# Layer two's mixer rescheduled, products of constants ahead of the gather, and the expert loads reordered in a two-layer block

## The chip, the cores and the metric

The kernel runs on one core of a Trainium2 chip. The metric is device time in microseconds, the median of three runs. One further execution was taken with the profiler; all rows below come from it.

## The reference, cut to what matters

Two layers over 256 tokens of x and 256 tokens of a context, 1024 wide. Each layer modulates its normed input, projects it, runs three mixers side by side (attention over 8 heads, a bidirectional state-space scan in chunks of 128, a long convolution called hyena) and projects their joined, normed outputs back. In the last layer only x's 256 tokens are wanted. Layer 0 then has a dense feed-forward stage, layer 1 a mixture of 8 experts of which each token uses 2.

```
for i in range(DEPTH):            # 2 layers, D = 1024
    hx, hc = modulated(rms_norm(x)), modulated(rms_norm(ctx))
    # q, k, v, z, xbc, dt, hy = split(h @ w_in)
    y = concat(rms_norm(attention(q, k, v)),             # 512 columns
               rms_norm(ssd(xbc, dt) * silu(z)),         # 256
               group_rms_norm(hyena(hy)))                # 256
    x = x + gate * (y @ w_out)                           # and ctx, in layer 0
    h = modulated(rms_norm(x))
    x = x + gate * (swiglu(h) if i == 0 else moe_swiglu(h))

def moe_swiglu(h):                # EXPERT_DIM = 2816, 8 experts, top 2
    top_v, top_i = top_k(h @ router, 2)
    combine = sum(one_hot(top_i) * softmax(top_v))
    return sum(combine[:, e] * swiglu(h, wg[e], wu[e], wd[e]) for e in range(8))
```

## The kernel before, in words

Each engine has its own program, written out in order; engines meet at semaphores. TensorE (PE) writes its results into PSUM banks of two rings: VectorE (DVE) empties the three banks of ring V, ScalarE (ACT) those of ring S. A product opens a bank (`open`, which waits until the ring's oldest bank is emptied) and closes it. So an engine that is late in emptying its ring stops TensorE at its next `open`. SyncE's queue (SP) issues nearly all loads, in its program's order: a wait there holds every load behind it.

Layer 0. `start_modulation` multiplies the conditioning vector with the tiles of w_ada (`ada_products`, L582), builds hyena's filters (`filter_stage`, L557 to L563) and turns the normed input into features by TensorE transposes (`to_features`, L626). `first_projections` follows: xbc, kvz, q and hy products (L546), mixed with the steps of the scan: `ssd_scores` (L880, two halves, each in a bank of ring V), `ssd_grams` (L888), `ssd_outputs` (L899, L905). `attention(0)` runs 32 units of (block, head), one per iteration: scores (L821), transposes of the probabilities (L831), products with v (L844); hyena's transforms (L942, L943) and the scan's rest hang on fixed iterations, listed in the tables HY_FWD, HY_SPEC, HY_INV, HY_NORM. `turn_y` turns the joined y of a block (L626), X_TURNS names its iterations, X_QUARTERS those of the output products. The dense stage (L1147, L1160) comes next and keeps TensorE busy from 466 to 938 us.

Layer 1. `second_projections` does q, `kvz_block` (L643, with the 8 columns of dt in L644), xbc, hy for all blocks that are needed. `attention(1)` has 16 units; in its first iterations VectorE also convolves hyena's six channels (L2166 on), weighs and takes the scan's states. `y_ready` tells that a block's y is complete (L2120 and L2130 are where VectorE goes on from there). `output(1)` turns both blocks, makes four products of 8 k-tiles with w_out (L546), and turns the normed result. `route` makes the router's logits, turns the features back to tokens (L994), and counts tokens per expert (L1001 to L1005). `gather` collects the first expert's tokens with a matrix of zeros and ones (L1015).

Experts. Each expert works 96 or 64 rows in `expert_job` through six steps of up to 512 of the 2816 hidden columns: `hidden` (L1035, L1042), a transpose (L1073), `down` (L1091, L1098), and `L1132` for the scatter to tokens. The weights of a step (6.29 MB: w_gate and w_up in two halves of rows each, and w_down) go to one of MSLOTS = 3 slots. SP loads them in order (`rows_loads` L1362, `down_loads` L1372) and waits ahead of each for the product that frees the slot (`upper_used`, `gu_full`, `down_used`). The first loads wait until layer 1's last output product is done.

## Time and profile before

| | us |
|---|---|
| runs | 1900.08, 1903.09, 1904.02 |
| median | 1903.09 |
| the profiled execution | 1905.59 |
| its span, first to last instruction | 1903.8 |
| TensorE busy | 1791.8 |
| VectorE busy | 551.0 |
| ScalarE busy | 257.3 |
| mean granted TensorE clock | 0.958 |

The span is the time from the first to the last instruction; 1.8 us of the execution lie around it. Busy time is summed over instructions, so a matmul that runs at half the clock counts double. The granted clock is 1.0 where TensorE ran at 2.4 GHz and 0.5 at 1.2 GHz. A row of a timeline gives the start, the time until the group's end, engine, line, operation, output and inputs, how many instructions, and in brackets how long the engine stood idle before it and whose end released it.

### The profile page before, as it was taken

To read this page: it belongs to the slowest core of one execution; us is meant where nothing else is said; L and a number is where in the kernel's file an instruction comes from. 1 tells how busy PE (TensorE), PEld (TensorE's weight loads), DVE (VectorE), ACT (ScalarE), POOL (GpSimd) and SP (SyncE) were. 2 spreads that over 40 slices of the span, in tenths; PEclk is the share of its full clock that TensorE was granted. 3 is DMA by queue.
4 is the path that set the end of the run, shared out by engine and by line. 5 is a ranking of instruction groups with operands and counts; after the bars stand their busy time and mean duration, and the time that the engine had idled before them with its cause. 6 is when DMAs were issued, how large, how long until landed. Compare 5 with 4: busy or idle time off the path is not lost.

```text
span 1903.8 us, 21751 instructions
## 1 busy us (share of the span) xinstructions
PE 1791.8 (94%) x9206; PEld 998.0 (52%) x9206; DVE 551.0 (29%) x1367; ACT 257.3 (14%) x592; POOL 32.9 (2%) x44
## 2 busy tenths in 40 slices
PE   5999799788999999999999978999999989998997
PEld 2454454564777777777656555444434333443442
DVE  2206566553332244210223862222010110101012
ACT  1221133222000000000022321101101000110010
POOL 0001000000000000000010000000000000000000
PEclk7999889899999999999999788899999989999999
DMA  9221242133755578553302013999999999999997
GB/s 335 106 77 62 104 177 88 45 105 117 236 200 198 166 263 298 202 177 100 122 34 78 1 43 126 394 388 394 390 393 388 387 394 390 393 386 393 387 394 262
DMA packets 227089, 437.46 MB, mean 230 GB/s; under 512 B 9640, under 2 KB 79656, under 8 KB 226856
## 3 DMA queue, kind: packets, MB, share of 16 engines
q1 hardware_dynamic: 226984, 435.99, 63.3%
q8 instruction: 75, 1.23, 0.3%
q14 instruction: 30, 0.25, 0.0%
HBM read 434.92 MB, written 1.05 MB: 229 GB/s over the span
## 4 chain that ended last, share of the span: by engine, by line
PE 73%; SPq 16%; DVE 5%; DMA 3%; issue 2%; ACT 1%; POOL 0%; POOLq 0%; DVEq 0%; ACTq 0%
PE bank L1147 16%; SPq L1362 13%; PE bank L546 12%; PE bank L1160 8%; PE bank L1035 7%; PE bank L1091 4%; PE bank L1042 3%; PE bank L643 3%; SPq L1372 3%; DMA mem<-in_moe_w_down 2%; PE bank L821 2%; PE bank L1098 2%; PE bank L661 2%; PE bank L844 1%; PE bank L582 1%
## 5 line engine op out<-in xcount | busy, mean ns | idle before, releaser
L1035 PE MATMUL bank<-mem,X 128*64 128x512 f32 (+1 forms) x1536 | 318.9, 562 | 0.7 <-ACT X L1452 0.7
L1147 PE MATMUL bank<-mem 128*128 128x256 f32 x1408 | 313.2, 381 | 1.5 <-ACT mem L1452 1.5
L1147 PEld LDWEIGHTS bank<-mem 128*128 128x128 f32 x1408 | 267.6, 191 | 50.8 <-issue 14.4
L546 PE MATMUL bank<-mem 128*128 128x512 f32 (+1 forms) x608 | 225.1, 528 | 3.1 <-ACT mem L1452 2.9
L1452 ACT ACTIVATE mem<-bank 128x512 f32<-128x512 f32 (+3 forms) x208 | 97.1, 481 | 750.8 <-PE bank L1147 446.6
L1035 PEld LDWEIGHTS bank<-mem,X 128*64 128x64 f32 x1536 | 104.5, 137 | 178.8 <-issue 170.4
L546 PEld LDWEIGHTS bank<-mem 128*128 128x128 f32 x608 | 116.5, 195 | 102.8 <-issue 94.3
L1757 DVE TENSOR_TENSOR GATE<-GATE,bank 128x256 f32<-128x256 f32 (+1 forms) x72 | 23.9, 359 | 483.0 <-ACT GATE L1452 483.0
L1160 PE MATMUL bank<-mem 128*128 128x512 f32 x352 | 158.1, 592 | 0.0
L1091 PE MATMUL bank<-mem,GATE 128*64 128x512 f32 x640 | 144.6, 594 | 1.0 <-DMA mem<-in_moe_w_down 1.0
L1452 ACT ACTIVATE GATE<-bank 128x256 f32<-128x256 f32 (+2 forms) x120 | 41.3, 372 | 534.4 <-PE bank L1035 372.7
L1160 PEld LDWEIGHTS bank<-mem 128*128 128x128 f32 x352 | 66.9, 190 | 65.8 <-issue 63.6
L1091 PEld LDWEIGHTS bank<-mem,GATE 128*64 128x64 f32 x640 | 45.2, 137 | 89.0 <-issue 86.7
L1042 PE MATMUL bank<-mem,X 128*32 128x256 f32 x1408 | 87.8, 380 | 0.0
L2470 DVE SCALAR_TENSOR_TENSOR Y<-mem,small,Y 128x512 f32<-128x512 f32 x112 | 84.1, 751 | 3.5
L1757 DVE TENSOR_TENSOR mem<-mem,bank 128x256 f32<-128x256 f32 (+1 forms) x64 | 27.5, 437 | 169.1 <-ACT mem L1452 160.8
L643 PE MATMUL bank<-mem 128*128 128x512 f32 x128 | 70.7, 645 | 1.9 <-ACT mem L1452 1.9
L1042 PEld LDWEIGHTS bank<-mem,X 128*32 128x32 f32 x1408 | 46.7, 110 | 47.4 <-issue 17.8
L1757 DVE TENSOR_TENSOR small<-bank,mem 128x8 f32<-128x8 f32 (+1 forms) x24 | 4.0, 166 | 187.3 <-PE bank L644 77.6
L821 PE MATMUL bank<-mem 64*128 64x512 f32 (+1 forms) x96 | 51.6, 622 | 1.7 <-DVE small L2087 0.6
L1415 POOL TENSOR_TENSOR small<-small 128x1 f32<-128x1 f32 (+4 forms) x30 | 31.9, 1065 | 1142.2 <-DVE small L1754 1142.1
L1757 DVE TENSOR_TENSOR mem<-mem 128x512 f32<-128x512 f32 (+3 forms) x88 | 46.9, 548 | 1.5
(231 smaller groups left out, 1404.6 us busy)
## 6 DMA issues: line engine op xcount, KB each, us to landing
mem<-in_moe_w_gate SPq DMA_DIRECT2D x80, 1024.0 KB, 15.1
mem<-in_moe_w_up SPq DMA_DIRECT2D x80, 1024.0 KB, 14.8
mem<-in_moe_w_down SPq DMA_DIRECT2D x40, 2048.0 KB, 16.6
mem<-in_w_ada SPq DMA_DIRECT2D x24, 1024.0 KB, 5.9
mem<-in_w_ada SPq DMA_DIRECT2D x10, 2048.0 KB, 8.1
mem<-in_ffn_w_gate SPq DMA_DIRECT2D x20, 1024.0 KB, 5.5
mem<-in_ffn_w_up SPq DMA_DIRECT2D x20, 1024.0 KB, 8.1
mem<-in_ffn_w_down SPq DMA_DIRECT2D x20, 1024.0 KB, 10.0
```

The costliest lines, as they stand in the source:

```text
L546: last = mm(o, lhsT(k), rhs(k), start=(k == 0), stop=(k == KD - 1))
L643: last = mm(o[:, :], ht[:, k, b * P:b * P + P], w[:, k, :], start=k == 0, stop=k == KD - 1)
L821: V.close(mm(o[:, 0:hi - lo], qt[64 * g:64 * g + 64, j, b * P:b * P + P], kt[64 * g:64 * g + 64, lo:hi]))
L1035: last = mm(o[64 * h:64 * h + 64, 0:n], xe[:, k, 0:64], gu[:, k, :, n // 2 * h:n // 2 * h + n // 2], start=k == 0, stop=k == KD - 1)
L1042: last = mm(bank[3][32 * q:32 * q + 32, 0:2 * P], xe[:, k, 64:ROWS], gu[:, k, :, P * q:P * q + P], start=k == 0, stop=k == KD - 1)
L1091: last = mm(bank[half][64 * half:64 * half + 64, :], mat[s][:, at64:at64 + 64], w, **ends(f))
L1147: last = mm(TILE_BANKS[n % 3][:, 256 * w:256 * w + 256], gu[:, k, w, f * P:f * P + P], ht[:, k, 256 * J:256 * J + 256], k == 0, k == KD - 1)
L1160: last = mm(bank[2 * b + half][:, :], at[n % 2][:, b * P:b * P + P], dn[:, f, half * 512:half * 512 + 512], s == 0 and f == 0, s == STEPS - 1)
L1362: sp.dma_start(mgu[i][:, k0:k0 + 4, x, 0:n], w[k0 * P:(k0 + 4) * P, lo:lo + n].rearrange("(k p) f -> p k f", p=P)).then_inc((upper_in, low ...
L1452: return nc.scalar.activation(o, i, func, **kw)
L1757: return v.tensor_tensor(o, a, b, op)
L2470: ins = v.scalar_tensor_tensor(out=a, in0=w, scalar=scale, in1=a, op0=ALU.mult, op1=ALU.add)
```

## The change

It has seven parts.

1. Layer 0's start: TensorE turns the first halves of the features (`turn_half`) around the fourth tile of the modulation, not behind it; the scales are computed in halves; filter stage 2 goes behind the features on TensorE and VectorE; ScalarE takes the features of blocks 0 and 1 ahead of the last modulation sums.
2. `first_projections`: `hy_product(3)` goes ahead of `ssd_scores(2)`, and `hy_product(4)` ahead of `ssd_scores(3)`.
3. `attention(0)`: block 1's hyena norm at iteration 19, not 18; the turns of y at 20 and 22, not 19 and 20; VectorE tells `y_ready` earlier within its iteration.
4. `second_projections`: context blocks without z (256 columns, not 512), the last xbc channel for x alone; the state products between the hy products 3 to 5. VectorE does the keys, four convolutions, the weighings, states and carry here, not in the attention loop.
5. `attention(1)`: the transforms of hyena start at iterations 3 and 9 (7 and 12 before), norms at 13 and 14 (16 and 17), the scan's scores, grams, outputs and norm at 0 to 7 (4 to 9). Block 0's y is turned inside the loop at 15.
6. `output(1)`, `route`: the first product goes ahead of block 1's turn; block 0's normed result is turned inside the last product; the logits are made for each block by itself; the features go to another place (`hx`); sizes and softmax weights go behind the gather's matrix. Five products of constants, whose results nobody reads, stand at four places.
7. Expert loads: SLOT_OF = [1, 0, 2]; step 0 is loaded as soon as both y are told, parts of steps 1 and 2 after the second and the fourth output product, the third down tile after x is complete. From the fourth step on the order and the waits are as they were.

The core of the diff:

```diff
+SLOT_OF = [1, 0, 2]
...
-        HY_FWD = [[(7, 8), (12, 13)], [(7, 8), (12, 13)]]
-        HY_SPEC = [[(8, 9), (13, 14)], [(8, 9), (13, 14)]]
-        HY_INV = [[(10, 11), (15, 16)], [(10, 11), (15, 16)]]
-        HY_NORM = [[17, 18], [16, 17]]
+        HY_CONV = [{i: [i] for i in range(6)}, {0: [4], 1: [5]}]
+        HY_TURN = [{i + 1: [i] for i in range(6)}, {0: [0, 1], 1: [2, 3], 2: [4, 5]}]
+        HY_FWD = [[(7, 8), (12, 13)], [(3, 4), (9, 10)]]
+        HY_SPEC = [[(8, 9), (13, 14)], [(4, 5), (10, 11)]]
+        HY_INV = [[(10, 11), (15, 16)], [(7, 8), (12, 13)]]
+        HY_NORM = [[17, 19], [13, 14]]
-        X_TURNS = {19: 0, 20: 1}
+        Y_TURNS = [{20: 0, 22: 1}, {15: 0}]
-        SCAN_STATES, SCAN_SEG, SCAN_GRAM, SCAN_OUT, SCAN_NORM = [0, 1, 2, 3], [4, 6], [5, 7], [6, 8], 9
+        SCAN_SEG, SCAN_GRAM, SCAN_OUT, SCAN_NORM = [0, 3], [1, 5], [2, 6], 7
...
                 filter_stage(0, 1)
+                ada_sums()
                 ada_products(0, 2)
                 ada_sums()
+                for b in range(2):
+                    c.hear(xn_ready)
+                    turn_half(b, 0, S)
+                ada_products(0, 3)
+                for b in range(2, NB):
+                    c.hear(xn_ready)
+                    turn_half(b, 0, S)
+                ada_sums()
+                for b in range(NB):
+                    turn_half(b, 1, V)
                 filter_stage(0, 2)
-                ada_products(0, 3)
-                ada_sums()
-                ada_sums()
...
-                    S.close(over_k(o[:, :], lambda k: w[:, k, ch * P:ch * P + P], lambda k: ht[:, k, :]))
+                    n = NTOK if layer == 0 or ch < 3 else SEQ
+                    S.close(over_k(o[:, 0:n], lambda k: w[:, k, ch * P:ch * P + P], lambda k: ht[:, k, 0:n]))
...
+                n = 512 if b in blocks_out(layer) else 256
                 for k in range(KD):
-                    last = mm(o[:, :], ht[:, k, b * P:b * P + P], w[:, k, :], start=k == 0, stop=k == KD - 1)
+                    last = mm(o[:, 0:n], ht[:, k, b * P:b * P + P], w[:, k, 0:n], start=k == 0, stop=k == KD - 1)
...
                 ssd_grams(layer, 1)
-                ssd_scores(layer, 2)
                 w = tile(384)
                 hy_product(layer, w, 3)
                 g_last = len(tile_done)
                 tile_done.append(None)
+                ssd_scores(layer, 2)
                 ada_products(0, LATE_TILES[1])
                 ada_sums()
                 ssd_outputs(layer, 1)
                 ssd_grams(layer, 2)
+                hy_product(layer, w, 4)
                 ssd_scores(layer, 3)
-                hy_product(layer, w, 4)
...
-                for ch in range(3, 6):
-                    hy_product(1, w, ch)
+                states(1, 0)
+                hy_product(1, w, 3)
+                states(1, 1)
+                hy_product(1, w, 4)
+                states(1, 2)
+                hy_product(1, w, 5)
+                states(1, 3)
...
+            def last_product(w):
+
+                pe.wait_ge(a_free, turned_y[1][0])
+                pe.wait_ge(v_free, turned_y[1][1])
+                lower, upper, o = S.open(), V.open(), V.open()
+                featured[0] = S.n, V.n - 1
+                for k in range(KD):
+                    if k == 6:
+                        c.hear(xn_ready)
+                        for r, turned_to, k0 in ((S, lower, 0), (V, upper, 4)):
+                            for q in range(4):
+                                lo = (k0 + q) * P
+                                last = nc.tensor.transpose(turned_to[:, q * P:q * P + P], xn[:, 0, lo:lo + P], ident)
+                            r.close(last)
+                    last = mm(o[:, :], ht[:, k, P:2 * P], w[:, k, :], start=k == 0, stop=k == KD - 1)
+                V.close(last)
+                tile_ends(V)
...
-                turn_y(0)
-                turn_y(1)
                 w0 = tile(512)
                 product(w0, 0)
+                turn_y(1)
                 product(w0, 1)
                 w1 = tile(512)
                 product(w1, 0)
-                product(w1, 1)
-                to_features(xn, [0, 1], xn_ready)
+                last_product(w1)
+                logits(0)
+                c.hear(o_free)
+                constants_times(2)
+                to_features(xn, [1], xn_ready)
+                featured[1] = S.n, V.n
+                constants_times(1)
+                logits(1)
+
+            def constants_times(n):
+
+                for _ in range(n):
+                    mm(bank[6][:, :], ident, const_b[:, 0:512])
...
                         S.close(last)
-                marks["h_turned"] = S.n
+                constants_times(1)
                 c.hear(sel_ready)
...
                     route()
-                    c.hear(o_free, 2)
+                    c.hear(o_free)
+                    constants_times(1)
                     gather(0)
+                    V.drained()
...
-                sp.wait_ge(*tile_done[own[-1][0]])
                 if layer == 0:
+                    sp.wait_ge(*tile_done[own[-1][0]])
...
+                        if e == 0:
+                            rows_loads(0, 0, 0, wg, wu)
+                            rows_loads(0, 0, 1, wg, wu)
+                            down_loads(0, 0, wd)
+                            sp.wait_ge(*tile_done[own[-2][0]])
+                            rows_loads(0, 1, 0, wg, wu)
+                            down_loads(0, 1, wd)
+                            rows_loads(0, 2, 0, wg, wu)
+                            sp.wait_ge(*tile_done[own[-1][0]])
+                            rows_loads(0, 1, 1, wg, wu)
+                            rows_loads(0, 2, 1, wg, wu)
+                            sp.wait_ge(x_ready, NB + 2)
+                            down_loads(0, 2, wd)
+                        for s in range(MSLOTS if e == 0 else 0, MSTEPS):
...
+                take_keys()
+                dve.wait_ge(a_free, marks["xsb", 1])
+                for b in range(NB):
+                    weigh(1, b)
+                    convolve_hy(1, b)
+                    take_states(1, b)
+                carry_states(1)
...
                     build_gather(0, 0, 0.0)
+                    sizes_and_weights()
```

## Rows read from the trace of the kernel before

**Rows 1.** The page, part 4: the chain that ended last, shares of the span by engine.

```profile
PE 73%; SPq 16%; DVE 5%; DMA 3%; issue 2%; ACT 1%; POOL 0%; POOLq 0%; DVEq 0%; ACTq 0%
```

**Rows 2.** Busy time by stage, engine by engine, then granted clock, DMA share, GB/s.

```profile
187.00:246.20 59.20, 46.70 (x229) 26.87 (x230) 32.10 (x101) 6.70 (x11) 0.00 (x0) 0.86 0.36 127
...
1046.91:1142.20 95.29, 80.53 (x388) 55.52 (x388) 71.06 (x211) 30.14 (x70) 4.48 (x5) 0.84 0.06 22
...
1172.20:1201.41 29.21, 21.46 (x106) 20.60 (x105) 15.70 (x67) 7.84 (x17) 0.55 (x1) 0.59 1.00 360
1201.41:1300.10 98.69, 97.38 (x859) 41.23 (x859) 17.31 (x93) 8.62 (x22) 0.00 (x0) 1.00 1.05 391
...
1172.60:1885.30 712.70, 685.39 (x4840) 289.14 (x4838) 99.01 (x306) 67.55 (x175) 0.55 (x1) 0.97 1.04 389
```

**Rows 3.** The chain's pieces from expert 1 on: start, length, what.

```profile
1529.11 14.26 DMA mem<-in_moe_w_down
...
1635.76 3.77 PE bank L1015 x32
...
1885.29 5.39 PE bank L1091 x24
```

**Rows 4.** SP's queue from 1240 to 1322: waited for, us, times, longest.

```profile
SPq L1362 <- PE bank L1035: 25.4, 7, 5.9
```

**Rows 5.** Timeline of TensorE, first projection of layer 0: start, us, instruction, idle before.

```profile
54.15 2.41 PE L546 MATMUL bank<-mem 128*128 128x512 f32 x5 [2.86 <-ACT mem L1452]
```

**Rows 6.** Timeline of TensorE, end of layer 0's scan.

```profile
190.02 1.16 PE L880 MATMUL bank<-const_b,small 128*128 128x128 f32 x8 [0.89 <-DVE Y L1757]
197.94 2.07 PE L880 MATMUL bank<-mem,small 128*128 128x128 f32 x8 [6.76 <-DVE mem L1757]
199.80 8.59 PE L546 MATMUL bank<-mem 128*128 128x512 f32 x16
...
219.41 2.07 PE L880 MATMUL bank<-mem,small 128*128 128x128 f32 x8 [3.97 <-DVE mem L1757]
221.28 8.09 PE L546 MATMUL bank<-mem 128*128 128x512 f32 x16
...
234.02 7.13 PE L546 MATMUL bank<-mem 128*128 128x512 f32 x16
```

**Rows 7.** Timeline of TensorE, the turn of y in layer 0.

```profile
356.35 1.97 PE L626 MATMUL bank<-const_b,Y 128*128 128x128 f32 x8 [7.85 <-DVEq L2120]
```

**Rows 8.** Timeline of TensorE, layer 1's projections.

```profile
979.33 1.10 PE L643 MATMUL bank<-mem 128*128 128x512 f32 x2
...
980.41 1.10 PE L643 MATMUL bank<-mem 128*128 128x512 f32 x2
...
992.31 27.71 PE L546 MATMUL bank<-mem 128*128 128x512 f32 x64
...
1022.45 7.15 PE L546 MATMUL bank<-mem 128*128 128x256 f32 x32
```

**Rows 9.** Timeline of VectorE, first iterations of layer 1's attention.

```profile
1048.18 0.69 DVE L2087 CUSTOM_DVE_ANT_0 mem<-bank,mem 128x512 f32<-128x512 f32 x1 [11.74 <-PE bank L821]
...
1070.60 0.68 DVE L2087 CUSTOM_DVE_ANT_0 mem<-bank,mem 128x512 f32<-128x512 f32 x1
```

**Rows 10.** Timeline of TensorE, from the last attention product to layer 1's output.

```profile
1140.05 1.97 PE L626 MATMUL bank<-const_b,Y 128*128 128x128 f32 x8 [7.64 <-DVEq L2120]
1142.25 1.97 PE L626 MATMUL bank<-const_b,Y 128*128 128x128 f32 x8 [0.23 <-DVEq L2130]
1144.02 28.13 PE L546 MATMUL bank<-mem 128*128 128x512 f32 x64
```

**Rows 11.** Timeline of TensorE, from the norms to the first expert product.

```profile
1176.54 1.97 PE L626 MATMUL bank<-const_b,Y 128*128 128x128 f32 x8 [3.52 <-DVE Y L1821]
1180.01 6.97 PE L546 MATMUL bank<-small,mem 128*128 128x8 f32 x32 [1.51 <-ACT mem L1452]
...
1194.45 6.27 PE L1015 MATMUL bank<-GATE,Y 128*128 128x128 f32 x32 [2.04 <-DVE GATE L2313]
```

More of the change, by code:

```diff
@@ L911, in hyena @@
                 hyu_st = hyu.rearrange("p (s t) d -> p s t d", t=2)
-                if 1 <= i <= 6:
-                    ch = i - 1
+                for ch in HY_TURN[layer].get(i, []):
                     c.hear(hconv_ready)
@@ L923, in hyena @@
                             continue
-                        if m == 0 and order == 0:
+                        if m == 0:
                             pe.wait_ge(a_free, marks["hturned", layer, 5])
@@ L1207, in _ @@
                     start_modulation()
-                    to_features(xn, range(NB), xn_ready)
                     first_projections()
@@ L1467, in squares, with features @@
                     c.done()
-            def features(layer, blocks, wh):
+            def features(layer, blocks, wh, told=False):
                 coef = coefs[layer]
                 for b in blocks:
-                    if b == 0 or (layer == 1 and b == 2):
+                    if not told and (b == 0 or (layer == 1 and b == 2)):
                         c.hear(coef_ready)
@@ L1628, in hyena @@
                 nb, n = 2 * ns, SEQ * ns
-                if 1 <= i <= 6:
-                    ch = i - 1
+                for ch in HY_TURN[layer].get(i, []):
                     take_copy(hyu[:, 0:nb, ch * P:ch * P + P],
@@ L2076, in attention @@
                 c.done()
+            def attention(layer):
+                nb = len(blocks_out(layer))
+                if layer == 0:
+                    take_keys()
                 us = units(layer)
@@ L2099, in attention @@
                     for b in blocks_out(layer):
+                        if i == y_told_at(layer, b):
+                            dve.sem_inc(y_ready, 1)
+                    for b in blocks_out(layer):
                         if i == att_norm_at(layer, b):
@@ L2260, in output, with take_logits @@
                 normalize(layer, [0])
+                features(layer, [0], 2)
                 add_product(1, 512, 512, 1)
-                features(layer, [0], 2)
                 normalize(layer, [1])
+                take_logits(0)
                 features(layer, [1], 2)
+                take_logits(1)
+            route_bank = []
+            def take_logits(b):
+                o = V.take()
+                V.give(v.tensor_copy(logit[:, b, :], o[:, 0:NE]))
             def route():
-                o = V.take()
-                V.give(v.tensor_copy(logit, o[:, 0:16].rearrange("p (b e) -> p b e", b=2)))
                 c.done()
@@ L2284, in route, with sizes_and_weights @@
                 c.tell(tt(top[:, 2, :], top[:, 2, :], top[:, 0, :], ALU.subtract), act_asked)
+                o = V.take()
+                route_bank.append(o)
+                far = 1.0e4
+                link(v.tensor_scalar(pos, sel, -(1.0 + far), far, ALU.mult, ALU.add))
+                link(tt(pos, pos, o[:, 0:16].rearrange("p (b e) -> p b e", b=2), ALU.add))
+            def sizes_and_weights():
+                o = route_bank[0]
+                link(v.tensor_scalar(few, o[:, 16:24], 64.5, None, ALU.is_lt))
+                link(v.tensor_scalar(wide, few, -1.0, 1.0, ALU.mult, ALU.add))
+                v.tensor_scalar(over[:, 0, :], o[:, 16:24], ROWS + 0.5, None, ALU.is_gt)
+                V.give(v.tensor_scalar(over[:, 1, :], o[:, 16:24], ROWS + P + 0.5, None, ALU.is_gt))
+                c.done()
                 c.hear(act_did)
```

173 lines of the change are left out of this document (88 added, 85 removed).

## The prediction

> **What bounds the kernel now.** I began with the chain that ended last. It gives TensorE 73%, the waits of SP's queue 16% and VectorE 5% of the span [rows 1]. So I looked for the place where it passes from TensorE to the loads, with the busy times by stage. From the first expert's first product at 1201.41 us to the last landing the DMA share stays at 1.04 to 1.05 [rows 2]: the experts' weights move at 389 GB/s without a break over 712.70 us. Their volume is 389 x 712.7 = 277 MB. Inside that stretch TensorE is busy 97.38 of expert 0's 98.69 us, but the chain runs through loads afterwards: a 2 MB down tile landed 14.26 us after its issue at 1529.11, and the last products start only when the last tile lands at 1885.29 [rows 3]. Between 1240 and 1322 us SP waited 25.4 us for expert products to free the slots of rows alone [rows 4]. So **expert 0 is bound by TensorE, with three slots full ahead of it, and the other seven are bound by the transfers.** The end of the kernel hangs on the first expert product (call it T0, 1201.41): whatever moves T0 moves the slots' release and with it the transfers; what starts the transfers earlier without moving T0 meets full slots.
>
> Ahead of T0 the kernel is a chain of TensorE work with a few holes. I read them stage by stage: the holes at the scan of layer 0 [rows 6], at the turn of y in both layers [rows 7, 10], and from layer 1's output to the gather, where the granted clock was 0.59 for 29 us [rows 2].
>
> **Layer 0's start (reordered transposes, halved scales, filter stage 2 later).** The first projection waits 2.86 us for ScalarE's features at 54.15 [rows 5]. The change lets the transposes run beside tile 3 of the modulation, and ScalarE take two blocks before that tile's sums: at best the 2.86 us go. Against it, filter stage 2 now stands behind the features on TensorE and VectorE, ahead of the projection, and the tile that it follows still lands at the same time. I take +0.7 us, bounds -3 and +2.
>
> **Hyena products ahead of the scan's scores, layer 0.** At 197.94 TensorE waits 6.76 us for VectorE to free a bank of its ring, and at 219.41 another 3.97; each of the two scores has 0.89 before its first half [rows 6]. That is 12.5 us. The third and fourth hyena products (16 matmuls each) are now put in front of these waits. They took 8.59 and 8.09 us, slowed after the gaps; the fifth, behind no gap, took 7.13 [rows 6]. With 7.0 each, the product covers the 7.92 us between the two halves of the first score nearly whole: from 189.1 it ends at 196.1, and the second half waits 0.7 of 6.76. Nothing of VectorE's own order is moved, and its 32 us of work in this stretch of 59 [rows 2] leave it room. Gain: 12.5 - 0.9 left + (8.59 + 8.09 + 7.13 - 3 x 6.9) = 14.7, and about 1.5 more on the small products that run at half rate behind the gaps: **-16 us**. If the wait merely moves to the outputs behind it, half is left: bounds -8 and -17. The dense stage behind it is TensorE without a hole, so it passes this on whole.
>
> **Turns of y in layer 0.** TensorE waits 7.85 us at 356.35 [rows 7]. The turns are put off by one and two iterations, block 1's hyena norm by one, and VectorE says y ready ahead of its other work. Part of the hole closes, but the first output product now comes later in a loop that TensorE fills anyway, and the last quarters may hang out behind it. I take +1 us, bounds -5 and +4.
>
> **Layer 1's projections.** Of the context's blocks z, and of the last xbc channel the context half, are no longer computed. Each product stands in the trace as two matmuls. A step of the kvz block (two of 512 columns and two of 8) takes 1.08 us, from 979.33 to 980.41 [rows 8]; of 8 columns one costs 6.97 / 32 = 0.22 [rows 11], which is the pace of the weight load, and at 256 columns I take the same. So 0.88 in place of 1.08 in 16 steps, -3.2, with -7 as the bound if the small ones hide. The xbc half saves half of a fourth of 27.71 [rows 8], 3.5. Four state products move in (3.4 us as they stand in the loop now) and wait some 1.7 for VectorE's first weighing. The loop so starts 1.6 us earlier (bounds +1 and -7).
>
> **Layer 1's attention loop.** In its first four iterations VectorE runs each score's statistics with a convolution (1.4 us), a weighing (0.75) and a state copy, then 3.6 us of carry: from the first score at 1048.18 to the fifth at 1070.60 are 22.4 us [rows 9]. All of these but the statistics go to the projection phase, where VectorE sat idle 11.74 us ahead of that first score. Left in the loop are 77 us of TensorE work (80.53 less the states) and some 57 of VectorE's 71 [rows 2]. I walked the iterations with the new stage numbers: the last attention product ends 76.4 us after the loop's start, not 85.5. Behind it VectorE now has the attention norm alone, for hyena's norms have moved from iterations 16 and 17 to 13 and 14: of the 7.64 and the second wait up to 1142.25 [rows 10] some 4 us remain, not 9.8. With the 1.6 of before, y of block 1 is there 1.6 + 9.1 + 5.9 = **16.6 us earlier**, bounds -8 and -22. The clock carries this sum: the loop ran at a granted 0.84 (between the levels 1.2 and 2.4 GHz), and 77 us of work at that clock are 65 at full clock.
>
> **Output, norms, logits, gather.** The 64 products take 28.13 us [rows 10]. Block 0's first 16 run before y of block 1 is there, its turn comes between them, and the other block's transposes ride inside the last product: the last product ends 19 us earlier, so 2.4 are new here. From there to T0 are 29.4 us now: two waits of 3.5 and 1.5, logits at 6.97, a gather of 6.27 [rows 11], which takes 3.77 in a later expert [rows 3]. After: half of the logits run beside block 1's norm, the softmax weights go behind the gather's matrix, and the five products of constants (two matmuls of 512 columns each, 2 x 28.13 / 64 = 0.88, together 4.4) stand in waits, of which some 2 us are still path. If they hold the clock, the gather comes to 3.8 and the tail to about 24: -5.5. If they don't, the gather stays 2.5 us longer. The row at issue is the clock of 0.59 at 21.46 us of busy in 29.21. Bounds -1 and -9. The Trainium skill ("TensorE: Matmul & The Clock Gate", section "Why this matters for your kernels") says to leave no idle gap between bursts of matmuls, as the rate falls back to half; the slowed gather behind these waits agrees, and by that rule alone the constants would give 2.5 us here.
>
> Layer 1 together: -16.6 - 2.4 - 5.5 = **-24.5**. Layer 0 gives 0.7 - 16 + 1 = -14.3. **T0 comes at about 1162.6, 38.8 earlier.**
>
> **The loads.** The first step goes to slot 1 as soon as both y are ready, 46 us before the place where the stream starts now (in that frame), the rest behind the output products. Three slots hold 18.9 MB, 48.5 us at 389 GB/s: all have landed before T0, where now only (1201.4 - 1172.6) x 0.389 = 11.2 MB have. But expert 0 is bound by TensorE (34.6 MB in 98.69 us, 351 GB/s), and at its end 49.6 MB have landed now, 15.0 ahead of use. The cap is 18.9 less what is under way (2 to 4 MB). So the head start is worth 0 to 1.9 MB, 0 to 5 us: I take **-2.5**. SP's new waits (product ends, the norm's reading) stand ahead of loads that all end before T0, with 24 us from the last product to it against 16 for the 6.3 MB that are left.
>
> **Sum.** -14.3 - 24.5 - 2.5 = -41.3. The profiled execution took 1905.59 (span 1903.8), so 1864.3; the median of the runs is 2.5 lower: **1861.8 us**.
>
> **Rivals.**
> 1. The head start counts in full (10%). Then the stream's end goes back by its whole lead: issue at 1112, 712.7 us of transfer to 1825, 18.5 from the last landing to the span's end (1903.8 - 1885.29) [rows 2, 3], so 1843.5 of span and, in the frame of the median, 1843. For it: in all 50-us stretches the share is the same 1.04, so nothing shows that the cap costs transfer. Against it: SP's 25.4 us of waiting for slots in expert 0 [rows 4]. The Trainium skill ("DMA: Bandwidth & Descriptors", section "Rules for kernel authors") says to issue early and wait late; what this trace shows against it is the slots.
> 2. Layer 1's loop is bound by VectorE's order, not by its amount (17%). Then the moved work shortens only the tail: -6 in place of -16.6, and the sum some -31: 1872.
> 3. The scan's wait moves to the outputs (8%): -8 in place of -16, so 1870; with rival 2, 1880.
> 4. Slower (3%): with the states and convolutions gone and waits between thin products, TensorE falls to 1.2 GHz for the whole loop of layer 1. Its 65 us of work at full clock become 130, against a stage of 95.3: T0 gains 14.3 + 8 and loses 35, and the kernel is some 12 us longer, 1915. It decides from a granted clock of about 0.55 in the loop, where it was 0.84 [rows 2].
> 5. The shortened work isn't on the path (2%), no change.
>
> **How the numbers follow.** Forecast 60%, rivals 10, 17, 8, 3 and 2. The forecast's own range by its bounds (the independent terms taken together) is 1853 to 1871. For 8 in 10 the range takes in rivals 2 and 3, singly and together, and reaches toward rival 1: 1845 to 1880. About 0.2% (4 us) is what a measurement of this kernel tells from no change; faster 0.95, same 0.02, slower 0.03.
>
> **What would show it.** In the profile after: no wait over 1 us at the scores of blocks 2 and 3, and the dense stage starting at about 452, not 466; layer 1's loop some 76 us long up to the last attention product; the gather in 3.8 us and a clock near 1 from the output to T0; T0 at 1163; the DMA share low just ahead of T0, SP waiting longer for TensorE in expert 0, and 389 GB/s from expert 1 on. The sum is wrong if the clock in layer 1's loop falls, if the scores still wait, or if the stream's end moves by far more or less than T0.

## The result, and the profile after

The changed kernel takes 1884.76 us (median of four runs, 1884.22 to 1887.98) against 1903.55 before: a ratio of 0.9906, interval 0.9892 to 0.992. Run again beside other kernels it took 1879.28 us (1872.41 to 1887.01), 0.9877 (0.986 to 0.9894). The forecast was 1861.8 us, range 1845 to 1880. So the kernel is faster by 19 to 25 us, about 1%, and not by 41. The profiled execution has a span of 1882.4 us; the page's first line, its row of the granted clock and its chain by engine, which answers to [rows 1]:

```profile
span 1882.4 us, 21773 instructions
...
PEclk8999989889999999999979789999999989998999
...
PE 86%; DVE 5%; SPq 3%; DMA 3%; issue 1%; ACT 1%; POOL 0%; POOLq 0%; DVEq 0%; ACTq 0%
```

The chain now runs through TensorE for 86%, and SP's queue is down from 16% to 3%: in this chain the loads no longer set the end, though the DMA share stays at 1.04 from expert 1 on. The mean clock, however, is 0.957, and was 0.958. By stage (busy time of PE, PEld, DVE, ACT, POOL with counts, then granted clock, DMA share, GB/s), the changed kernel:

```profile
187.00:229.67 42.67, 41.82 (x229) 24.24 (x229) 31.95 (x101) 6.25 (x11) 0.00 (x0) 1.00 0.49 175
229.67:456.10 226.43, 204.81 (x826) 120.62 (x826) 119.95 (x293) 66.27 (x158) 9.05 (x11) 0.89 0.26 90
...
963.44:982.90 19.46, 19.46 (x64) 16.77 (x65) 3.51 (x7) 0.42 (x2) 4.39 (x2) 0.53 0.00 0
1040.46:1130.94 90.48, 82.57 (x381) 59.36 (x381) 58.98 (x181) 28.51 (x69) 3.38 (x4) 0.79 0.07 24
1161.97:1180.98 19.01, 16.27 (x109) 12.57 (x109) 10.77 (x44) 5.99 (x13) 0.54 (x1) 1.00 1.05 390
1180.98:1279.65 98.67, 97.36 (x859) 41.41 (x859) 20.95 (x113) 8.62 (x22) 0.00 (x0) 1.00 0.91 327
1279.65:1866.00 586.35, 570.23 (x3893) 229.18 (x3891) 66.56 (x147) 51.01 (x136) 0.00 (x0) 0.98 1.04 389
```

And three stretches of the kernel before that answer to the second, third and fourth of them:

```profile
246.06:466.02 219.96, 197.25 (x826) 116.40 (x826) 119.95 (x293) 66.27 (x158) 9.17 (x11) 0.92 0.27 92
973.33:992.31 18.98, 18.98 (x65) 10.50 (x65) 3.51 (x7) 0.38 (x1) 4.39 (x2) 0.91 0.00 0
1046.91:1132.41 85.50, 78.56 (x380) 53.95 (x380) 63.95 (x193) 29.55 (x69) 1.36 (x2) 0.86 0.00 1
```

The scan's stage is full now (clock 1.00). But three others run at a lower clock than before: from the scan to the dense stage 0.89 against 0.92, the context's kvz blocks 0.53 against 0.91, and layer 1's loop 0.79 against 0.86. Against them stands the tail from the last output product to the first expert product, 0.59 before [rows 2] and 1.00 now.

Step by step, in the order of the forecast's sum, with the second profiled execution of the same kernel beside it (span 1870.5 us). Each number is a difference of stage lengths, after less before:

| step | forecast | first profile | second profile |
|---|---|---|---|
| start and scan of layer 0 | -15.3 | -16.4 | -14.4 |
| attention 0 and output, up to the dense stage or layer 1's q | +1 | +6.5 | -0.9 |
| layer 1's projections (108.39 before) | -1.6 | +3.4 | -3.2 |
| layer 1's loop, to the last attention product (85.5 before) | -9.1 | +5.0 | +5.1 |
| from there to the last output product (39.6) | -8.3 | -8.5 | -8.5 |
| from there to the first expert product, T0 (29.4) | -5.5 | -10.4 | -10.4 |
| T0 to the end (702.4): the loads | -2.5 | -1.0 | -0.9 |
| sum | -41.3 | -21.4 | -33.3 |

**The scan** did what the forecast said. From the product ahead of it (at 185.03 before, 185.07 and 187.02 in the two profiles) to its end it is 16.4 us shorter in both, so the start took 0.0 and +2.0. The timeline of TensorE in the changed kernel, answering to [rows 6]: the third hyena product first, at full rate, and of the 6.76 us 0.85 are left.

```profile
189.10 7.13 PE L556 MATMUL bank<-mem 128*128 128x512 f32 x16
196.07 1.05 PE L910 MATMUL bank<-const_b,small 128*128 128x128 f32 x8
197.97 1.16 PE L910 MATMUL bank<-mem,small 128*128 128x128 f32 x8 [0.85 <-DVE mem L1830]
...
211.93 1.06 PE L910 MATMUL bank<-mem,small 128*128 128x128 f32 x8
```

**The turn of y in layer 0** answers to [rows 7]. The 7.85 us ahead of it are 0.85, but the first output product behind it waits 4.24 and runs at half rate (6.59 us where the next ones take 3.72):

```profile
337.00 1.97 PE L652 MATMUL bank<-const_b,Y 128*128 128x128 f32 x8 [0.85 <-DVEq L2191]
...
347.63 6.59 PE L556 MATMUL bank<-mem 128*128 128x256 f32 x16 [4.24 <-DVE mem L2224]
```

**The context's kvz blocks** answer to [rows 8]. In the first profile the narrow step takes 1.28 us from 966.26 on, more than the wide one did (1.08):

```profile
963.44 0.67 PE L671 MATMUL bank<-mem 128*128 128x256 f32 x2 [1.91 <-ACT mem L1521]
...
966.26 1.20 PE L671 MATMUL bank<-mem 128*128 128x256 f32 x2
967.26 0.43 PE L672 MATMUL bank<-mem 128*128 128x8 f32 x2
```

In the second profile of the very same kernel it takes 0.66:

```profile
964.26 0.68 PE L671 MATMUL bank<-mem 128*128 128x256 f32 x2
...
964.92 0.68 PE L671 MATMUL bank<-mem 128*128 128x256 f32 x2
```

**The loop.** The same score product takes 2.07 us at one place and 1.12 at another, and a wait of 1.94 us stands at the second fall. The clock is down three times, some 9, 37 and 67 us after the loop's start and for 13.7, 10.2 and 13.7 us, at the same places in both profiles. The rows show a slow and a full score product, the wait at the second fall and the one ahead of the third:

```profile
1057.18 2.07 PE L852 MATMUL bank<-mem 64*128 64x512 f32 x2
...
1070.51 1.12 PE L852 MATMUL bank<-mem 64*128 64x512 f32 x2
...
1077.70 1.55 PE L929 MATMUL bank<-X,mem 64*128 64x128 f32 x8 [1.94 <-DVE mem L1830]
...
1106.76 0.66 PE L861 MATMUL bank<-const_b,mem 128*128 128x128 f32 x4 [2.02 <-ACT mem L1521]
```

**From the loop to T0** answers to [rows 10, 11]: the wait for block 1's y is hidden behind the first product, the logits stand apart, and the gather takes 3.84 in place of 6.27.

```profile
1130.94 7.08 PE L556 MATMUL bank<-mem 128*128 128x512 f32 x16
...
1140.31 13.97 PE L556 MATMUL bank<-mem 128*128 128x512 f32 x32 [1.41 <-issue]
...
1169.14 1.92 PE L556 MATMUL bank<-small,GATE 128*128 128x8 f32 x16 [0.80 <-DVE GATE L1914]
...
1176.41 3.84 PE L1074 MATMUL bank<-GATE,Y 128*128 128x128 f32 x32 [0.24 <-DVE GATE L2420]
1180.98 3.65 PE L1094 MATMUL bank<-mem,X 128*64 128x512 f32 x16 [0.73 <-issue]
```

**The loads.** SP's waits for TensorE in expert 0, from 1180.98 to 1300, answer to [rows 4]: slots are full. For the products of 64 rows (L1094) SP waits 39.2 us and for those of 32 rows (L1101) 40.3; in the 119 us from T0 on the kernel before had 26.8 and 11.2. The moved volume per time in expert 0 falls from 391 [rows 2] to 327 GB/s (the windows above), and is 389 again from expert 1 on. From the chain, answering to [rows 3], two waits for a down tile are left, and the last products no longer wait for one:

```profile
SPq L1420 <- PE bank L1101: 40.3, 6, 14.1
SPq L1420 <- PE bank L1094: 39.2, 10, 5.9
```

```profile
1507.56 14.27 DMA mem<-in_moe_w_down
...
1685.43 13.82 DMA mem<-in_moe_w_down
...
1863.79 5.33 PE bank L1150 x24
```

### The profile page after: what moved, and what is told of

The parts are those of the page before. It is cut to its first block, busy times and chain, and to the rows that moved or that the text cites. A ratio compares the mean times of both kernels' runs of the same rounds, so it can differ in the third digit from the quotient of the medians.

```text
span 1882.4 us, 21773 instructions
## 1 busy us (share of the span) xinstructions
PE 1792.6 (95%) x9216; PEld 1003.8 (53%) x9216; DVE 550.4 (29%) x1370; ACT 255.5 (14%) x592; POOL 32.3 (2%) x44
## 3 DMA queue, kind: packets, MB, share of 16 engines
HBM read 434.92 MB, written 1.05 MB: 232 GB/s over the span
## 4 chain that ended last, share of the span: by engine, by line
PE 86%; DVE 5%; SPq 3%; DMA 3%; issue 1%; ACT 1%; POOL 0%; POOLq 0%; DVEq 0%; ACTq 0%
PE bank L1206 16%; PE bank L1094 15%; PE bank L556 11%; PE bank L1219 8%; PE bank L1150 7%; PE bank L1101 5%; PE bank L671 3%; SPq L1420 3%; PE bank L1157 2%; PE bank L852 2%; PE bank L689 2%; DMA mem<-in_moe_w_down 1%; PE bank L592 1%; PE bank L874 1%; DVE mem L1830 1%; PE bank L1191 1%
## 5 line engine op out<-in xcount | busy, mean ns | idle before, releaser
L1094 PE MATMUL bank<-mem,X 128*64 128x512 f32 (+1 forms) x1536 | 320.4, 564 | 0.7 <-issue 0.7
L556 PE MATMUL bank<-mem 128*128 128x512 f32 (+1 forms) x592 | 218.5, 526 | 8.0 <-DVE mem L2224 4.2
L1094 PEld LDWEIGHTS bank<-mem,X 128*64 128x64 f32 x1536 | 105.2, 138 | 179.7 <-issue 172.3
L1219 PE MATMUL bank<-mem 128*128 128x512 f32 x352 | 158.1, 592 | 0.0
L1101 PE MATMUL bank<-mem,X 128*32 128x256 f32 x1408 | 87.8, 380 | 0.0
L671 PE MATMUL bank<-mem 128*128 128x512 f32 (+1 forms) x128 | 70.1, 642 | 1.9 <-ACT mem L1521 1.9
L1101 PEld LDWEIGHTS bank<-mem,X 128*32 128x32 f32 x1408 | 46.7, 110 | 47.4 <-issue 17.8
L1521 ACT ACTIVATE mem<-mem,small 128x512 f32<-128x512 f32 (+1 forms) x48 | 31.2, 650 | 126.4 <-DVE small L2181 126.4
```

The costliest lines, as they stand in the source:

```text
L556: last = mm(o, lhsT(k), rhs(k), start=(k == 0), stop=(k == KD - 1))
L671: last = mm(o[:, 0:n], ht[:, k, b * P:b * P + P], w[:, k, 0:n], start=k == 0, stop=k == KD - 1)
L1094: last = mm(o[64 * h:64 * h + 64, 0:n], xe[:, k, 0:64], gu[:, k, :, n // 2 * h:n // 2 * h + n // 2], start=k == 0, stop=k == KD - 1)
L1101: last = mm(bank[3][32 * q:32 * q + 32, 0:2 * P], xe[:, k, 64:ROWS], gu[:, k, :, P * q:P * q + P], start=k == 0, stop=k == KD - 1)
L1219: last = mm(bank[2 * b + half][:, :], at[n % 2][:, b * P:b * P + P], dn[:, f, half * 512:half * 512 + 512], s == 0 and f == 0, s == STEPS - 1)
L1521: return nc.scalar.activation(o, i, func, **kw)
```

## The experiments

The theory after the result: **the clock took it back.** TensorE's work was cut and reordered as planned, but in the loop, in the kvz blocks and around layer 0's attention TensorE ran at 1.2 GHz for longer than before, where the rebuilt order leaves short waits between thin products. The runs below test whether a held clock gives the time back; whether the waits or the thinness of the products bring a fall, no run separates. Rivals: the loop is bound by VectorE's order (rival 2 of the prediction); narrower work is simply worth less than I took; the loads' head start hides or shows more than I took. Stage lengths below are read from each run's profile: layer 1's projections / loop / loop's end to T0 / T0 to the end.

| kernel | us (median) | ratio to before | projections | loop | to T0 | to the end |
|---|---|---|---|---|---|---|
| before | 1903.55 | 1 | 108.4 | 85.5 | 69.0 | 702.4 |
| changed | 1884.76 | 0.9906 (0.9892 to 0.992) | 111.8 | 90.5 | 50.0 | 701.4 |
| changed, again | 1879.28 | 0.9877 (0.986 to 0.9894) | 105.2 | 90.6 | 50.0 | 701.5 |
| no_constants | 1885.7 | 0.9915 (0.9899 to 0.9931) | 111.8 | 90.6 | 57.1 | 701.2 |
| kvz_wide | 1882.53 | 0.99 (0.9883 to 0.9917) | 112.0 | 90.6 | 50.0 | 701.4 |
| kvz_const | 1881.97 | 0.9879 (0.9865 to 0.9894) | 105.3 | 90.3 | 51.7 | 703.6 |
| scores_first | 1896.32 | 0.9962 (0.9948 to 0.9976) | 111.8 | 90.7 | 50.1 | 701.2 |
| loop_const | 1864.43 | 0.9791 (0.9778 to 0.9805) | 111.8 | 76.0 | 54.2 | 702.2 |
| loads_late | 1889.49 | 0.9927 (0.9913 to 0.994) | 105.2 | 89.6 | 51.0 | 711.9 |
| hold_all | 1850.49 | 0.9716 (0.9703 to 0.973) | 105.3 | 75.6 | 51.4 | 701.4 |
| hold_old_turns | 1855.01 | 0.9744 (0.9727 to 0.9761) | 105.3 | 76.0 | 54.2 | 701.9 |
| hold_start | 1848.71 | 0.9714 (0.9695 to 0.9733) | 105.3 | 75.4 | 51.7 | 701.1 |
| hold_kvz_wide | 1860.08 | 0.977 (0.9754 to 0.9785) | 110.4 | 75.3 | 51.5 | 701.7 |
| before_hold | 1900.74 | 0.9986 (0.9975 to 0.9997) | 110.2 | 83.1 | 65.4 | 704.7 |

Totals of one program spread by up to 15 us (the changed kernel took 1872 to 1887 on one chip), and its two profiles differ in where the clock falls in layer 0 and the kvz blocks, so a few us are read from the stage, not from the total.

**no_constants**: the five products out.

```diff
-                for _ in range(n):
+                for _ in range(0):
                     mm(bank[6][:, :], ident, const_b[:, 0:512])
```

> The changed kernel without its five products of constants. Theory (the products hold TensorE's clock from the output to the gather): the last product to the first expert product takes 19.0 us with them at a granted clock of 1.00; without them a good part of that stretch falls to 1.2 GHz, the gather takes 6.3 us in place of 3.8, and T0 comes 5 to 8 us later: 1890 to 1893 us. Rival (they only cost their own 5.1 us of TensorE, some 3 of it on the path): 1881 to 1882 us.

The total, 1885.7, lies between the two expected ranges and can't be told from the changed kernel's. The stage can: from the loop's end to T0 57.1 us and not 50.0, and from the last product on at a granted 0.61 and not 1.00. The timeline of TensorE, second logits and gather:

```profile
1164.60 3.55 PE L556 MATMUL bank<-small,GATE 128*128 128x8 f32 x16 [1.66 <-DVE GATE L1914]
...
1175.33 6.50 PE L1074 MATMUL bank<-GATE,Y 128*128 128x128 f32 x32 [1.28 <-DVE GATE L2420]
```

The gather takes 6.50 where it takes 3.84 with the constants. So they bring 7 us in their stage, while this execution's layer 0 happened to end 5.6 us sooner than that of the changed kernel's first profile.

**kvz_wide** and **kvz_const**: the context's blocks wide again; and two products of constants behind the wait ahead of them.

```diff
-                n = 512 if b in blocks_out(layer) else 256
+                n = 512
```

```diff
                 V.drained()
+                constants_times(2)
                 kvz_block(1, w, 2)
```

> The context's kvz blocks of layer 1 are made 512 columns wide again (z is computed and thrown away); the rest as changed. Theory (the narrow products run at a granted 1.2 GHz, 19.5 us from 963.4 to 982.9, and so save nothing): at 512 columns the clock comes back after some 3.4 us as in the kernel before, the two blocks take 18 to 19 us, and the xbc products start at full clock: 1883 to 1885 us. Rival (less work is less time, the clock falls whatever the width): 16 steps grow by 0.2 us at full or more at half clock, 1888 us or more.

> Two products of constants more, in the 1.9 us in which TensorE waits for ScalarE's features ahead of the context's first narrow kvz block. Theory (the idle wait is what takes the clock down): the two blocks run at full clock, 16 steps of 0.88 us, 14 us in place of 19.5, and the xbc products start at full clock: 1878 to 1880 us. Rival (the narrow pairs of 256 and 8 columns can't hold the clock themselves): the fall comes within the block all the same, 1883 to 1885 us.

Wide again, the projections take 112.0 us, about as much as the narrow ones' 111.8 (the two blocks 19.0, as expected): the narrowing saved nothing while the clock was down. With two products ahead the projections take 105.3 in all four kernels that have them (kvz_const, hold_all, hold_old_turns, hold_start), though these products start only behind the wait, from 965.79 on in kvz_const, and cost 2.8 us themselves. Without them the changed order shows 111.8 four times and 105.2 twice, in one profile each. The totals, 1882.53 and 1881.97, miss their expected ranges by 0.5 and 2 us, their intervals overlap, and they decide nothing.

**scores_first**: the two hyena products behind the scores again.

```diff
+                ssd_scores(layer, 2)
                 w = tile(384)
                 hy_product(layer, w, 3)
...
-                ssd_scores(layer, 2)
...
+                ssd_scores(layer, 3)
                 hy_product(layer, w, 4)
-                ssd_scores(layer, 3)
```

> Only the order of the hyena products and the scan's scores in layer 0's first projections is put back: scores of blocks 2 and 3 first, hyena products 3 and 4 behind them. Theory (this reorder removed 12.5 us of waits and some half-rate work, but attention 0 lost 3.4 us of clock at its start to it): scan's end 14 to 15 us later, attention's start faster again, 1895 to 1898 us. Rival (the wait was only moved to the steps behind): 1885 to 1892 us.

The waits of 6.76 and 3.97 us are back, to the hundredth [rows 6], and the kernel is 11.6 us slower than in its first result, 17 slower than in its second:

```profile
200.18 2.08 PE L910 MATMUL bank<-mem,small 128*128 128x128 f32 x8 [6.76 <-DVE mem L1830]
...
221.79 2.08 PE L910 MATMUL bank<-mem,small 128*128 128x128 f32 x8 [3.97 <-DVE mem L1830]
```

From the product ahead of the scan (187.28) to the scan's end (248.50) it takes 61.2 us, against 44.6 in both profiles of the changed kernel. So the reorder is worth 16.6 us there, as forecast.

**loop_const**, with **after_again** (the changed kernel) beside it: seven products at four iterations of layer 1's loop: ahead of the second score, ahead of the scan's steps of iterations 1 and 6, behind the scores of 2 and 12.

```diff
+                    if layer == 1 and i == 1:
+                        constants_times(1, 7)
...
+                    if layer == 1 and i == 2:
+                        constants_times(1, 7)
+                    if layer == 1 and i == 12:
+                        c.hear(o_free)
+                        constants_times(2)
...
                     if layer == 1:
+                        if i in (1, 6):
+                            constants_times(1 if i == 1 else 2, 7)
                         scan(i)
```

> The changed kernel itself, as the yardstick on the chip of the three runs beside it. All theories: 1883 to 1887 us. In its trace the layer-0 stage from the scan's end to layer 1's first product varies with where TensorE's clock falls (691.5 and 699.1 us in runs with the same code), while layer 1's projections (111.8), its loop (90.5) and the stretch from the loop's end to the first expert product (50.0) repeat within 0.3 us.

> Seven products of constants at the places in layer 1's attention loop where TensorE waits just ahead of the three falls of its clock (iterations 1, 2, 6 and 12). Theory (the loop is TensorE's work at a granted 0.79, 37.5 of its 90.5 us at 1.2 GHz): the falls are put off or shortened, the loop takes 76 to 85 us, the kernel 6 to 14 us less. Rival (the loop is bound by the order of VectorE's work): the loop stays at 90 us or grows by the constants' 3 to 6 us, the kernel 1884 to 1891.

The loop's window in loop_const, columns as above:

```profile
1033.90:1109.93 76.03, 72.94 (x395) 50.51 (x395) 58.99 (x181) 28.29 (x69) 3.38 (x4) 0.99 0.08 28
```

90.6 us became 76.0 with more work in them: the clock is 0.99 and not 0.79, VectorE's work is the same 59 us. The rival falls, for nothing in VectorE's order was touched. Of the 14.6 us, 4.2 are lost again from the loop's end to T0 (54.2 for 50.0), where the clock now falls: the first output product takes 9.72 us there and 7.08 in the changed kernel.

```profile
1109.93 9.72 PE L556 MATMUL bank<-mem 128*128 128x512 f32 x16
```

What after_again was expected to repeat it repeated for the loop and the tail; not for the projections, where the clock held this time, and its median of 1879.28 lies below the expected range.

**loads_late**: the first loads wait for the last output product again.

```diff
                         if e == 0:
+                            sp.wait_ge(*tile_done[own[-1][0]])
                             rows_loads(0, 0, 0, wg, wu)
```

> The experts' first loads wait again for layer 1's last output product, as in the kernel before; slots, order and all else as changed. Theory (three slots cap the lead, but the tail behind that product is now 19.0 us, not 29.4): 19 us x 389 GB/s = 7.4 MB have landed at T0 against 11.2 before and 18.9 changed; at the end of expert 0 the lead is 11 MB and not 15, and the end comes some 9 us later: 1892 to 1896 us. Rival A (the head start counts in full, 36 us): 1915 us and more. Rival B (the head start is worth nothing): 1884 to 1887 us.

From T0 to the end 711.9 us, 10.4 more than changed; the total is 10.2 above that of after_again, which ran on the same chip, and a little below the expected range. The first load is issued at 1150.17 with T0 at 1169.10, in the changed kernel at 1134.74 with T0 at 1180.98: 18.9 against 46.2 us ahead of T0. Expert 0 itself has to wait for a tile:

```profile
1150.17 0.37 SPq L1420 DMA_DIRECT2D mem<-in_moe_w_gate  x1
...
1191.29 3.29 PE L1101 MATMUL bank<-mem,X 128*32 128x256 f32 x32 [4.06 <-DMA mem<-in_moe_w_up]
```

Both rivals fall. The 27.3 us of earlier start are worth 10: as much as the tail has shrunk, from 29.4 to 19.0 us, for loads that start behind the last output product have that much less time to fill the slots before T0.

**hold_all**: constants at every wait ahead of the gather, the kvz and loop edits above and these in layer 0 (in its attention also one at iteration 1 and three at 21, so eight there, not six).

```diff
                     first_projections()
+                    constants_times(2, 7)
                     turn_qk(layer)
...
+                    if layer == 0 and i == 20:
+                        c.hear(o_free)
+                        constants_times(2, 7)
...
                     turn_y(2)
+                    c.hear(o_free)
+                    constants_times(2)
                     turn_y(3)
...
+                    constants_times(2)
                     filter_stage(1, 1)
...
+                    constants_times(3)
                     to_features(xn, [3], xn_ready)
+                    constants_times(1)
```

> Products of constants at every place ahead of the gather where TensorE waits and its clock was seen to fall: two ahead of the narrow kvz blocks, seven in layer 1's loop, six at the start of layer 0's attention and at its first turn of y, eight in layer 0's output. Theory (the clock took the gain back): 6.6 us from the kvz blocks, 6 to 14 from the loop, 3 to 10 from layer 0: 1855 to 1870 us. Rival (the constants cost what they give): 1878 to 1888 us.

1850.49 us, faster than both kernels and a little under the range that was expected; the five runs lie within 5 us. Its loop:

```profile
1024.06:1099.66 75.60, 72.51 (x395) 50.09 (x395) 58.99 (x181) 28.29 (x69) 3.38 (x4) 1.00 0.08 28
```

**before_hold**: the same on the order of before, ahead of its first turn of y in layer 0, in layer 1's loop (one more at iterations 1, 5 and 12), ahead of the turn behind it and in the tail.

```diff
+                        if i == 19:
+                            c.hear(o_free)
+                            constants_times(5, 7)
...
+                        if i < 4 or i == 5:
+                            constants_times(2 if i == 0 else 1, 7)
...
+                constants_times(6)
                 turn_y(0)
                 turn_y(1)
...
-                to_features(xn, [0, 1], xn_ready)
+                to_features(xn, [0], xn_ready)
+                constants_times(3)
+                to_features(xn, [1], xn_ready)
+                constants_times(1)
```

> The kernel before, unchanged in order, with products of constants at its own waits ahead of the gather: the same places in layer 0 and the kvz blocks, nine in layer 1's loop and ahead of its turn of y, seven from the norms to the gather. Theory (the rebuilt order is worth its price only if the clock holds, and the clock alone is worth less than both together): layer 0 gives 5 to 10, loop and turn 7 to 10, the tail 8 to 12 us, of which the later start of the loads against T0 takes 8 back: 1877 to 1888 us. Rival (the constants alone do everything, the new order nothing): 1850 to 1860 us.

1900.74 us, 0.14% below before. Both expectations miss. The loop of the old order with its clock held, and TensorE's time for the constants alone in it:

```profile
1046.78:1129.85 83.07, 78.92 (x399) 53.05 (x400) 63.92 (x193) 29.41 (x69) 1.36 (x2) 0.96 0.00 1
...
1046.78:1129.85 83.07, 9.41 (x19) 0.96 0.00 1
```

At 0.96 it takes 83.1 us, 2.4 less than at 0.86. TensorE's other work has shrunk by 9.1 us (78.56 to 69.51) and its idle time by 2.8 (6.94 to 4.15), but the nine constants take 9.4 themselves, several of them where TensorE had not waited (1054.76, 1059.19, 1063.61). In loop_const seven constants take 7.1 us, the other work shrinks by 16.7 and the idle time by 4.8. So the run shows that these constants do not pay on the old order; what the clock alone would be worth there, with fewer or better placed ones, stays open. Up to layer 1's q the run gains 1.9 us and the projections lose 1.8; the stretch behind the loop gives 3.6 and the loads take 2.3 of that back.

**hold_old_turns, hold_start, hold_kvz_wide**, all on hold_all. The first puts the turns of y back to iterations 19 and 20 and the norm to 18; the second adds nine products in layer 0's start; the third makes the kvz blocks wide.

> The kernel with constants at all waits (1850.5 us), with the turns of y in layer 0 put back to iterations 19 and 20 and block 1's hyena norm to 18. Theory (this part of the change is worth about nothing, forecast at +1 us): 1848 to 1853 us, the stage from the scan's end to the dense layer within 3 us. Rival (the later turns close the 7.9 us hole): 1854 us or more.

> The kernel with constants at all waits (1850.5 us), with nine more in layer 0's start, where the clock is down for 27 of the first 56 us. Theory (TensorE's work between the tiles of the modulation and the first projection is on the path): 1844 to 1849 us. Rival (the start is bound by the tiles' landing): 1849 to 1853 us.

> The kernel with constants at all waits (1850.5 us), with the context's kvz blocks of layer 1 at 512 columns again (z computed and thrown away). Theory (at full clock a step of the narrow block takes 0.66 us, as in one run of the changed kernel, and a wide one 1.08, so the narrowing is worth 16 x 0.42 = 6.7 us as long as the clock holds): 1855 to 1859 us, the two blocks 5 to 7 us longer. Rival (it is worth nothing here either, as without the constants): 1849 to 1852 us.

With the old turns the total is 1855.01, in the rival's range, but the ratio's interval overlaps that of hold_all at its edge (0.9727 against 0.973). Of the 4.5 us, 2.8 stand between the loop's end and T0, where the clock was down longer in this execution. From the scan's end to layer 1's q it is 686.7 against 684.5, but the scan ended 2.8 us later in hold_all, and q starts at 918.2 and 918.8. So what the later turns are worth, on which the forecast had a cost of 1 us, can't be told. hold_start's T0 came 4.4 us sooner, but its total overlaps hold_all's: inconclusive. The wide blocks cost 5.1 us of the projections (110.4 against 105.3), the low end of what was expected, and 9.6 in the total, just above its range: narrowing pays once the clock holds, by 5 us in its stage; the rest of the 9.6 has no row of its own, and the run was on another chip.

## Why the prediction was wrong

**The step that failed is layer 1's attention loop**, "the last attention product ends 76.4 us after the loop's start, not 85.5". It ended after 90.5, in each of the seven profiles without constants in the loop within 1 us. That is 14.1 us of the missing 20. The text itself said "The clock carries this sum", and named 77 us of work at the old 0.84. These alone are more than 76.4 us. (The rows give 74.5: the four state products took 6.0 us in the old loop, two of them at half rate, and not 3.4. Even so under 2 us were left for all waits.) So the figure needed a clock well above the old one, and no term paid for that. Instead the clock fell: 37.5 us at 1.2 GHz, where the old loop at 0.86 had some 24. By half of that time, some 19 us, the loop is longer than at full rate. loop_const shows the other half: with the clock held the same order ends after 76.0 us. Its nearness to 76.4 is in part chance, as 7.1 us of constants are in it; but that the order was good for such a loop, and that the clock took it away, is shown.

Rival 4 had this mechanism, at 3%, as all or nothing: half rate throughout, decisive from a clock of 0.55. It came partly, 0.79, and was enough to take a third of the forecast. Rival 2 gave 1872 and so the better number, by a mechanism that loop_const refutes.

**The projections** missed by the same cause in some executions: -1.6 forecast, +3.4 or -3.2 measured. I took 0.88 us for a narrow step; it is 0.66 at full rate, and 1.28 at half. The 0.22 it was built from was read at 1180.01, in a stretch at the lower level; at full rate a product of 8 columns takes 0.14 (0.28 for two). The bound of +1 was too tight, as no row of before showed narrow steps behind that wait.

**Attention 0** (+1 forecast, bounds -5 and +4) was +6.5 in the first profile, beyond its bound, and -0.9 in the second. In the first the clock was down 6.8 us longer than before at the attention's start, 6.8 longer at the first turn of y and again behind the last one, where the second profile kept it at full rate. Whether the later turns themselves gave or cost anything stays open.

**Right:** the scan (-16 against -16.4, with the start at +0.7 against 0.0 and +2.0), the early y for the output (-8.3 against -8.5), and the cap on the loads. "I take -2.5" was -1.0 and -0.9, within its bounds; SP's longer waits in expert 0 are as the text had them, and rival 1's full head start isn't there. One sign failed: the DMA share was to be low just ahead of T0 with all three slots landed, but in the last 10 us it was 1.05, and 46.3 us at 377 GB/s make 17.4 of the 18.9 MB. The Trainium skill ("DMA: Bandwidth & Descriptors", section "Rules for kernel authors") says to issue early and wait late; here issuing 27.3 us earlier was worth 10 us.

**The tail** was better than forecast, -10.4 and not -5.5, and 1.4 beyond its bound of -9: without the constants 7 us of it are lost, where I had put 2.5 on them. The gather alone is 2.66 of that; the rest is the logits, turns and transposes ahead of it (the second logits 3.55 against 1.92), which I had left at their old rate. The Trainium skill ("TensorE: Matmul & The Clock Gate", section "Why this matters for your kernels") asks for no long idle gaps between bursts; the tail agrees, at 1.00 with the products in its waits and 0.61 without. In the loop the clock fell without a long wait: the longest wait ahead of the three falls was 2.02 us, and only 7.9 of its 90.5 us were idle at all.

Chances and range: the forecast's own case had 60% with no term for a changed clock. Its range took in rivals 2 and 3 up to 1880, and the first result lies 5 us above, the second just inside.

## What to carry to other kernels

Cost a reordered stretch of TensorE's work at both clock levels, and ask of each new short wait between thin products whether it is where the clock falls; count the time at the lower level in the profile after, stage by stage, before looking for a new wait. A reorder and products that hold the clock can need each other: the order as changed, with five products in its tail, gave 19 to 25 us, products on the old order 2 to 3 after their own price, both 54. Count such products' own time, and put them into waits. Here a head start for transfers was worth about the time by which the work ahead of their use had shrunk (10 us).

## What was not expected

- One program's executions on one chip lay 15 us apart (1872.41 to 1887.01). Only the fastest of them has a profile; against the first result's (1884.22) its stages differ where the clock falls at other places. The same 2.53 us wait at the last turn of y in layer 0 took the clock down in the changed kernel's first profile (398.87, the next product 9.06 us) and not in that of no_constants.
- A stretch of narrow products can stay at the lower level for 20 us without any idle time: the kvz blocks of the first profile, 19.46 us busy of 19.46 at 0.53. In the second profile the clock came back within the same blocks.
- Two wide products whose results nobody reads, placed behind a wait and not in it, were followed by full clock in four kernels of four, with one profile each (in kvz_const after 3.4 us at the lower level); why the place behind the wait does as well was not tried further.
